# A decoder layer on eight cores: TensorE's waits gathered ahead of its short products, and the first and last tile's edges reordered

### What is the reference?

```python
xn = rms_norm(h, mix_norm)
proj = xn @ w_in + b_in      # q k v | cb cc cx | ga gc
attn = sliding_window_attention(q, k, v, sinks)   # blocks of 128, this and the previous one
conv = cb * causal_depthwise_conv(cc * cx, conv_w)
merged = sigmoid(ga) * (attn @ w_attn_branch) + sigmoid(gc) * (conv @ w_conv_branch)
h = h + merged @ w_out
hn = rms_norm(h, ffn_norm)
gate, val = split(causal_depthwise_conv(hn @ w_up, ffn_conv_w))
h = h + (silu(gate) * val) @ w_down
return rms_norm(h, final_norm)
```

### What does the change do?

On TensorE the waits of a block's scores and of `pv` are taken out of these functions (`scores_ready`, `pv_ready`) and stand ahead of `pv`; those of the first scores stand ahead of v's last 8 products. `pv` waits for v only in block 0. The waits for the attention and convolution rows stand only ahead of the first branch product.

In the head, the constants' load is split (8 columns on ACT's queue, the rest after x on SP's), VectorE's waits for the whole and for the sinks' exponentials move behind its nT, weights are issued in smaller pieces between the roots, and 3 instead of 5 `warm` products follow the last rows. Tile 1's rows (`x_rows`) are made ahead of w_out's sums, and the norm weights G1 are loaded among its x rows. In the last tile, the last subtile's second half of columns is made as two of 256; sum, product with the norm's weights and square go by parts, the final scaling is half on ScalarE and half on VectorE, and each half has its own store.

```diff
-MIX_LOADS = [(0, 1), (1, 1), (2, 2), (4, 2)] + [(i, 3) for i in range(6, 42, 3)] + [(42, 4), (46, 4)]
+MIX_LOADS = [(0, 1), (1, 1), (2, 1), (3, 1), (4, 2)] + [(i, 3) for i in range(6, 42, 3)] + [(42, 4), (46, 4)]
...
+    order.append(("dd", ntiles - 1, 3, 2))
...
-            def project(t, it):
+            def project(t, it, ready=False):
                 key = slot_use(t, it)
                 ap = weights(t, it)
-                bank_free(pe, key)
+                if not ready:
+                    bank_free(pe, key)
                 for kc in range(8):
                     ins = pe.matmul(bank(key), ap[:, kc * 128:(kc + 1) * 128], nT[:, kc, :], start=kc == 0, stop=kc == 7)
                 ins.then_inc(full(key)[0], 1)
+            def scores_ready(t, qb):
+                if qb == 0:
+                    pe.wait_ge(qk_done, 5 * t + 5)
+                    if t > 0:
+                        pe.wait_ge(kvh_done, 2 * t - 1)
+                for pc in ([1] if (t == 0 and qb == 0) else [0, 1]):
+                    for kv in range(2):
+                        bank_free(pe, ("sc", t, qb, pc, kv))
+                bank_free(pe, ("cx", t, qb))
...
             def scores(t, qb):
                 for pc in ([1] if (t == 0 and qb == 0) else [0, 1]):
-                        pe.wait_ge(qk_done, 5 * t + 5)
-                        if t > 0:
-                            pe.wait_ge(kvh_done, 2 * t - 1)
-                        bank_free(pe, key)
                         pe.matmul(bank(key), KT[kv * 64:(kv + 1) * 64, kcol:kcol + 128],
...
+            def pv_ready(t, qb):
+                pe.wait_ge(mk_done, 4 * t + qb + 1)
+                if qb == 0:
+                    pe.wait_ge(v_done, t + 1)
+                    if t > 0:
+                        pe.wait_ge(kvh_done, 2 * t)
+                for kv in range(2):
+                    bank_free(pe, ("p%d" % kv, t, qb))
...
             def pv(t, qb):
-                pe.wait_ge(mk_done, gq + 1)
-                pe.wait_ge(v_done, t + 1)
-                if t > 0:
-                    pe.wait_ge(kvh_done, 2 * t)
                     key = ("p%d" % kv, t, qb)
-                    bank_free(pe, key)
...
+            def down_last(q):
+                key = ("dd", L, 3, 1 + q)
+                bank_free(pe, key)
+                for j in range(22):
+                    ap, n = w_down(j)
+                    ins = pe.matmul(bank(key)[:, 0:256], actT[:, j, 384:512], ap[:, 512 + q * 256:768 + q * 256],
+                                    start=j == 0, stop=j == 21)
+                ins.then_inc(full(key)[0], 1)
...
-                warm((2, 2, 2, 5)[s])
+                warm((2, 2, 2, 3)[s])
...
                 for s in range(NSUB):
+                    if s == 3:
+                        scores_ready(t, 0)
                     for kc in range(8):
...
                 scores(t, 0)
                 for c in range(4):
-                    project(t, 6 + 3 * c)
+                    project(t, 6 + 3 * c, ready=True)
                         turn_attn(t, c - 1)
                     project(t, 8 + 3 * c)
+                    pv_ready(t, c)
+                    if c < 3:
+                        scores_ready(t, c + 1)
                     pv(t, c)
                     if c < 3:
                         scores(t, c + 1)
...
-                    if turned(t):
+                    if c == 0 and turned(t):
                         pe.wait_ge(at_done, n_at(t, 3))
-                    else:
+                    elif c == 0:
                         pe.wait_ge(aT_in[0], n_aT(t, 2))
                         pe.wait_ge(aT_in[1], n_aT(t, 3))
...
-                    pe.wait_ge(convT_done, 4 * t + 4)
+                    if c == 0:
+                        pe.wait_ge(convT_done, 4 * t + 4)
...
+                        if t == L and s == 3 and hh == 1:
+                            down_last(0)
+                            down_last(1)
+                        else:
+                            down(t, s, hh, range(22))
...
-            act.dma_start(out=cbf[:], in_=cbf_d).then_inc(cbf_in, 16)
-            act.dma_start(out=cst[:], in_=cst_d[:, 0:C_G1]).then_inc(cst_in, 16)
+            def square_last():
+                k = out_slot(L, 3)[0]
+                for i, (lo, hi) in enumerate(LAST_PARTS):
+                    act.wait_ge(dd_done, 8 * L + 6 + i + 1)
+                    act.wait_ge(sq_done, n_row("o", L, 1 if i == 0 else 2) + max(i - 1, 0))
+                    if i == 0:
+                        act.wait_ge(rs_done, n_row("o", L - 1, 3))
...
+                act.wait_ge(rs_done, n_row("o", L, 3))
+                act.wait_ge(gx_done, 3)
+                act.activation(out=X[:, k, 0:512], in_=tmp[0][:], func=AF.Copy, scale=rs[:, 11:12]).then_inc(la_done, 1)
+                act.wait_ge(la_done, 1)
+                act.dma_start(out=out_d[S_TOK - 128:S_TOK, 0:512], in_=X[:, k, 0:512]).then_inc(la_out, 16)
...
+            act.dma_start(out=cst[:, C_GM:C_G1], in_=cst_d[:, C_GM:C_G1]).then_inc(gm_in, 16)
...
+            def rows_last():
+                k = out_slot(L, 3)[0]
+                for i, (lo, hi) in enumerate(LAST_PARTS):
+                    key = ("dd", L, 3, i)
+                    dve.wait_ge(*full(key))
+                    dve.tensor_tensor(out=X[:, k, lo:hi], in0=bank(key)[:, 0:hi - lo], in1=X[:, k, lo:hi],
...
+                    dve.tensor_tensor(out=tmp[lo // 512][:, lo % 512:lo % 512 + hi - lo], in0=X[:, k, lo:hi], in1=G1[:, lo:hi],
...
+                dve.wait_ge(rs_done, n_row("o", L, 3))
+                dve.wait_ge(sq_done, n_row("o", L, 2) + 3)
+                dve.wait_ge(gx_done, 3)
+                dve.tensor_scalar(out=X[:, k, 512:1024], in0=tmp[1][:], scalar1=rs[:, 11:12], scalar2=0.0,
...
+            def x0_turned(s):
+                dve.wait_ge(gm_in, 16)
+                dve.wait_ge(*full(("nx", 0, s)))
+                dve.tensor_tensor(out=nT[:, :, s * 128:(s + 1) * 128],
+                                  in0=bank(("nx", 0, s)).bitcast(BF16).rearrange("p (k t) -> p k t", k=8),
...
+            for s in range(NSUB):
+                if s < 2:
+                    dve.wait_ge(rs_done, n_row("x", 0, s))
+                    dve.wait_ge(x_in[s], 16)
+                    dve.tensor_scalar(out=xsb[s][:], in0=X[:, s, :], scalar1=rs[:, s:s + 1], scalar2=0.0,
+                                      op0=ALU.mult, op1=ALU.add).then_inc(x0v_done, 1)
+                else:
+                    x0_turned(s - 2)
+            x0_turned(2)
+            x0_turned(3)
...
-            dve.wait_ge(sk_done, 2)
-            for s in range(NSUB):
-                dve.wait_ge(*full(("nx", 0, s)))
...
                 if t == 0:
                     dve.wait_ge(g1_in, 16)
+                    for s in range(NSUB):
+                        x_rows(1, s)
                 for s in range(NSUB):
-                    if t == 0 and s == 3:
-                        x_rows(1, 2)
-                        x_rows(1, 3)
                     wout(t, s)
-                    if t == 0 and s < 2:
-                        x_rows(1, s)
                     if t == L and s > 0:
                         h_rows(L, s - 1)
...
             root("x", 0, 0)
-            root("x", 0, 1)
             load_mixer(0)
             load_mixer(1)
+            load_mixer(2)
+            root("x", 0, 1)
+            load_mixer(3)
+            load_mixer(4)
             root("x", 0, 2)
-            load_mixer(2)
+            load_mixer(5)
             root("x", 0, 3)
-            for n in range(3, len(MIX_LOADS)):
+            for n in range(6, len(MIX_LOADS)):
...
-            for s in range(NSUB):
-                load_x(0, s)
+                lo = 512 if t == L and s == 3 else 0
+                sp.dma_start(out=out_d[r0:r0 + 128, lo:D], in_=X[:, k, lo:D]).then_inc(o_out[k], 16)
+            load_x(0, 0)
+            load_x(0, 1)
+            sp.dma_start(out=cbf[:], in_=cbf_d).then_inc(cbf_in, 16)
+            load_x(0, 2)
+            load_x(0, 3)
+            sp.dma_start(out=cst[:, 0:C_GM], in_=cst_d[:, 0:C_GM]).then_inc(cst_in, 16)
             for t in range(ntiles):
                 if t == 0:
                     sp.wait_ge(wm_in[-2], 16)
-                    sp.dma_start(out=G1[:], in_=cst_d[:, C_G1:C_G1 + D]).then_inc(g1_in, 16)
...
+                        if t == 0 and s == 3:
+                            sp.dma_start(out=G1[:], in_=cst_d[:, C_G1:C_G1 + D]).then_inc(g1_in, 16)
                         load_x(t + 1, s)
```

More of the change, by code:

```diff
@@ L251, in build_nc @@
         cst_in = newsem("cst_in")
+        gm_in = newsem("gm_in")
         g1_in = newsem("g1_in")
@@ L679, in scalar_program @@
                 for s in range(NSUB):
+                    if t == L and s == 3:
+                        square_last()
+                        break
                     act.wait_ge(dd_done, 8 * t + 2 * s + 2)
@@ L854, in vector_program @@
                     dve.wait_ge(h_in[k], 16 * (turn + 1))
```

(22 more changed lines are left out.)

26 lines of the change are left out of this document (16 added, 10 removed).

### Where does the old version spend its time?

The page is one execution under the profiler, slowest core; times in us unless marked ns, Lnnn a source line. Parts: engine busy times, 40 slices in busy tenths (PEclk is TensorE's granted clock), DMA queues, the critical chain, the costliest instruction groups (busy, mean ns, idle before and its releaser), DMA issues.

```text
span 1690.3 us, 28908 instructions; the slowest of 8 cores (1683.5 to 1690.3 us)
## 1 busy us (share of the span) xinstructions
PE 1668.7 (99%) x8339; PEld 766.3 (45%) x8339; DVE 959.2 (57%) x1418; ACT 688.6 (41%) x1383; POOL 530.5 (31%) x903
## 2 busy tenths in 40 slices
PE   7999999999999999999999999999999999999998
PEld 3434444444444444444444444444444444444443
DVE  2545464545546564627738647557377385574672
ACT  3434343443434343425515425345155253352451
POOL 4130413131221303234414424234144143342440
PEclk8999999999999999999999999999999999999999
DMA  8983130404050322679921120120211201201201
GB/s 155 166 202 83 41 120 11 149 7 150 14 150 14 94 69 57 132 123 214 151 63 63 26 100 1 38 88 1 64 63 26 92 9 38 88 1 51 75 1 50
DMA packets 115178, 128.49 MB, mean 76 GB/s; under 512 B 79056, under 2 KB 79312, under 8 KB 115024
## 3 DMA queue, kind: packets, MB, share of 16 engines
q1 hardware_dynamic: 99120, 95.96, 18.1%
q0 software_dynamic: 15616, 30.41, 11.4%
q10 hardware_dynamic: 288, 0.26, 0.1%
HBM read 96.21 MB, written 41.94 MB: 82 GB/s over the span
## 4 chain that ended last, share of the span: by engine, by line
PE 97%; DVE 1%; DMA 1%; issue 1%; POOL 0%; ACT 0%; SPq 0%; DVEq 0%; POOLq 0%; ACTq 0%
PE ps L533 36%; PE ps L374 27%; PE ps L436 18%; PE ps L423 6%; PE ps L505 3%; PE ps L510 3%; PE ps L386 1%; PE ps L405 1%; PE ps L473 1%; DMA s_X<-x 1%; DMA s_nT<-s_xsb 0%; DVE s_tmp L804 0%; DVE s_nT L769 0%; PE ps L415 0%; POOL s_W L872 0%
## 5 line engine op out<-in xcount | busy, mean ns | idle before, releaser
L533 PE MATMUL ps<-s_hnT,s_W 128*128 128x512 bf16 x2816 | 609.1, 379 | 0.0
L849 DVE SCALAR_TENSOR_TENSOR s_tmp<-ps,s_cst,s_tmp 128x511 f32<-128x511 f32 x704 | 478.3, 742 | 117.4 <-POOL s_tmp L989 102.1
L374 PE MATMUL ps<-s_nT,s_W 128*128 128x512 bf16 x2112 | 478.9, 382 | 5.9 <-DMA s_nT<-s_xsb 3.6
L533 PEld LDWEIGHTS ps<-s_hnT,s_W 128*128 128x128 bf16 x2816 | 275.5, 98 | 332.3
L670 ACT ACTIVATE s_tmp<-ps,s_cst 128x512 f32<-128x512 f32 x352 | 241.1, 687 | 223.8 <-PE ps L533 216.7
L374 PEld LDWEIGHTS ps<-s_nT,s_W 128*128 128x128 bf16 x2112 | 202.6, 98 | 258.5 <-issue 28.7
L981 POOL TENSOR_TENSOR s_actT<-s_tmp,s_tmp 128x512 bf16<-128x512 f32 x176 | 224.3, 1275 | 126.4 <-ACT s_tmp L657 126.1
L820 DVE TENSOR_TENSOR s_tmp<-ps,s_tmp 128x512 f32<-128x512 f32 x128 | 88.3, 691 | 193.0 <-PE ps L505 182.4
L940 POOL TENSOR_TENSOR s_mergedT<-s_tmp,s_tmp 128x512 bf16<-128x512 f32 x64 | 102.9, 1608 | 219.0 <-DVE s_tmp L820 219.0
L645 ACT ACTIVATE s_tmp<-ps,s_cst 128x512 f32<-128x512 f32 x128 | 87.0, 687 | 182.8 <-PE ps L374 182.7
L552 ACT ACTIVATE s_tmp<-s_X 128x1024 bf16<-128x1024 f32 x32 | 33.8, 1057 | 252.5 <-DVE s_X L858 252.5
(11 more groups left out here) (83 smaller groups left out, 1287.2 us busy)
## 6 DMA issues: line engine op xcount, KB each, us to landing
s_X<-x SPq DMA_DIRECT2D x32, 512.0 KB, 6.0
h<-s_X SPq DMA_DIRECT2D x32, 512.0 KB, 3.1
s_X<-h SPq DMA_DIRECT2D x32, 512.0 KB, 5.7
out<-s_X SPq DMA_DIRECT2D x32, 512.0 KB, 2.6
s_W<-wst POOLq DMA_DIRECT2D x24, 512.0 KB, 13.0
s_W<-wst POOLq DMA_DIRECT2D x12, 768.0 KB, 36.7
hn<-s_xsb SPq DMA_DIRECT2D x32, 256.0 KB, 3.1
s_W<-wres POOLq DMA_DIRECT2D x2, 1024.0 KB, 68.7
```

The source lines that it names most:

```text
L374: ins = pe.matmul(bank(key), ap[:, kc * 128:(kc + 1) * 128], nT[:, kc, :], start=kc == 0, stop=kc == 7)
L533: ins = pe.matmul(bank(key), W[:, m, kc * 128:(kc + 1) * 128], hnT[:, kc, :], start=kc == 0, stop=kc == 7)
L849: dve.scalar_tensor_tensor(out=a[:, lo:T], in0=bank(("up", t, m))[:, 0:T - lo], scalar=cc(C_FW + m * 3 + kk), in1=a[:, lo:T], op0=ALU.mult ...
```

### How fast was the old version?

| what | value |
| --- | --- |
| median of 3 runs | 1691.13 us |
| profiled execution: time, its span | 1691.85 us, 1690.3 us (core 7) |
| spans of the 8 cores | 1683.5 to 1690.3 us |
| PE busy | 1668.7 us (99%) |
| DVE, ACT, POOL busy | 57%, 41%, 31% |
| chain that ended last, PE's part | 97% |
| feed-forward products in that chain | 36% (L533) and 18% (L436) |

### What happened to the run time?

About level: a run takes 0.45% less time than it did.

The changed kernel takes 1682.76 us (median), against 1690.59 for the kernel before on the same chip: a ratio of 0.9955, with a 95% interval of 0.9940 to 0.9969. 1681.1 was predicted. In some executions the cores of one die or of both show a lower clock and take longer; the ratios and the medians of the experiments leave these out, and where hardly an execution of a kernel was free of this, the four cores that show nothing of it are compared alone. The profiled execution of the changed kernel took 1682.8 us. Its slowest core is core 4, and all cores now lie within 2.3 us of each other. The clock stands at 0.997 or 0.998 on all eight [before: rows 1].

What follows compares the result with a forecast made beforehand. TensorE's products were taken to bound the kernel nearly everywhere. 2.8 + 0.9 + 3.3 + 2.9 + 1.6 - 1.5 = 10.0 us off the profiled 1691.85 gave 1681.85, the median 0.7 below: 1681.1 us, range 1676 to 1686.5.

Steps and rivals of the forecast that it cites:

- Head, 2.8: Start of the kernel: TensorE's first product at 20.8 instead of 23.64, 2.8 us earlier; ends 2.0 and 3.4.
- Half clock in the head, 0.9: First 40 products: half of the 1.84 us lost at half clock is saved, 0.9, between 0 and 1.8.
- Gap, 3.3: Between tiles 0 and 1: TensorE's idle time falls from 3.58 to 0.3 us, 3.3 saved.
- half clock behind it, 2.9: Tile 1's 40 products after the gap: no half clock any more, 2.9 us saved, between 0 and 2.9.
- The later of the two times: Tile 1's rows: every root waits for the row ahead; four rows take 7.6 us, end at 114.
- Waits in the blocks, -1.5: Mixer blocks: hold in v delays first scores 0.47, VectorE's pace hides the scores' saving; together 1.5 us slower.
- Tail, 1.6: Last tile's end: smaller last sum and square, scaling on two engines; 1.6 us saved, between 1.0 and 2.0.
- (a): Mixer blocks: the scores' 0.29 us really comes home in 28 groups, 1671.5 us; chance 0.07.
- (b): Ahead of tile 1: gap does not close, 1.5 us of idle and half clock stay, 1685.2 us; chance 0.15.
- (e): Head: not shortened, because x rows come later beside the weights, 1684.8 us; chance 0.07.
- (c): Mixer blocks: nothing is won back, 0.8 us lost in seven tiles, 1685.2 us; chance 0.08.
- (d): Tiles 1 to 7: idle ahead of `pv` brings half clock once per tile, 20 us, 1701; chance 0.03.

Runs made afterwards that it cites:

- blocks_undone: The changed kernel with TensorE's waits in the blocks put back where they were before: 1679.83 us, ratio 0.9933 to the kernel before.
- rows_alone: The kernel before with only tile 1's four rows made ahead of w_out's sums (G1's load not moved): 1685.15 us, ratio 0.9966.
- blocks_alone: The kernel before with only the change's placement of TensorE's waits in the mixer blocks: 1693.72 us, ratio 1.0016.
- v_behind: The changed kernel with the first scores' waits behind v's last 8 products instead of ahead: 1679.16 us, ratio 0.9930 to the kernel before.
- best_again: Rerun of the changed kernel plus v's waits behind v, early exponential table, cc in first scores' bank, roots ahead of loads: 1671.8 us, ratio 0.9889.
- bank_ring: The changed kernel with cc of blocks 1 to 3 in the bank of its block's first scores: 1680.72 us, ratio 0.9940 to the kernel before.

### Why was the prediction right, and where it was not?

The time came within 1.7 us. The profiled execution gained 9.0 us where 10.0 were forecast; the other 0.7 is the distance between this execution and the median, which I took over from the kernel before and which is nearly nothing in the change (1682.8 and 1682.76). That the sum is so near is in part luck, as two of its terms were off by 1 and 2 us in opposite directions.

- **Head, 2.8.** Measured 2.73 from slowest core to slowest core (23.64 to 20.91). The last root ended at 16.5, for which I had 16.6, and the cast, the turn and the step behind it are in the rows as derived. Ahead of it the chain is another one. POOL did not run through from its first root: it waited 1.18 us for the second square, whose rows of x landed only at about 10.3. The first root ended 0.6 us sooner (8.26) and the six load issues took 4.3 us instead of 4.9, which made up for it. So this term is right in part by luck, and the other cores began between 18.4 and 20.5.
- **Half clock in the head, 0.9.** Too small for the slowest core. The first products took 8.58 where 10.48 had stood, so 1.9. Halving the loss was a guess between ends, and the outer end was right. But these are two different cores. On five cores of the change, which begin before 20 us, half clock lasts past the first product, and from it to v they take 8.8 to 9.2 us, against 8.41 on core 4.
- **Gap, 3.3, and half clock behind it, 2.9.** The gap fell from 3.58 to 0.41, 3.2 saved, and the 40 products from 11.49 to 8.65, 2.8 saved. The later of the two times, with each root waiting for a row, is what happened: rows 1.93 apart, for which I had 1.9. From the first row's start to the last one's end that is 3 x 1.93 + 1.28 = 7.1 us, not the 7.6 that I wrote; the end at 114 goes with 7.1. The trace agrees with the rule of the Trainium skill's page SBUF — State Buffer (SBUF: two separate sides) that the prediction cites: a root took 1.46 us beside a row and 0.55 in the head.
- **Waits in the blocks, -1.5.** This is the step that failed: measured, it is about 3 us. The hold in v (0.47 predicted, 0.45 measured), the scores' 0.54 and VectorE's 6.55 (measured 6.54) were right. But I let the last block win 0.2 back, gave tile 7 nothing to lose and let tile 0 lose 0.1. The value products of block 3 came at 25.83 as before, since the wait that ended last was the cc product's bank wait for convT and not the mask. Tiles 1 to 6 lost 2.7 together. Tile 7 lost 0.7, but 0.24 of that is not owed to the waits, as blocks_undone has it too. Tile 0 did not lose, it gained 0.2. I had expected tiles 2 to 6 to be 0 to 0.4 us longer each, and they are 0.3 to 0.8 longer. The mechanism was right in direction, and named the wrong wait.
- **Tail, 1.6.** Measured 1.76. But the last 44 products of 256 columns took 0.2 us more than the 22 of 512 had, 4.91 against 4.75, where I had said that they cost the same.

Gains of 2.7 + 1.9 + 3.2 + 2.8 + 1.8 and 0.2 in tile 0, less 2.7, 0.7 and 0.2, are 9.0 us, which is the difference of the two spans (1690.3 and 1681.3). The head and the tail have no run of their own. Together they are what parts rows_alone from blocks_undone, 5.3 us by the medians and 5.6 by the ratios; the terms above give 6.2, less the 0.24 of tile 7. How it divides between them is read from the rows alone.

Of the rivals, (a) fell with blocks_alone; (b) and (e) did not occur. (c) had the mechanism right, nothing won back, but its 0.8 us per tile was nearly twice what the hold costs. (d), the clock, did not occur: it stayed at 1.00 from tile 1 on through all mixer tiles, with 0.15 to 0.6 us of idle in each block. The Trainium skill's page TensorE: Matmul & The Clock Gate (A second HAM failure mode: psum-queue depth-cycling) tells of a kernel in which such short idle moments made the clock swing; in this trace they did not.

What stays open: a stretch of 0.3 to 0.4 us that VectorE loses in single blocks, on all cores alike, in tiles 5, 6 and 7 of the change and in tiles 0, 2, 3 and 6 of the kernel before. In v_behind, blocks_undone and best_again it stands ahead of the same three operations as in the change. VectorE's instructions come in the same order in all four, while TensorE's waits and the times differ, so it goes with the place in VectorE's program. That it moved into tile 7 fits the 0.24 us above. No run was made for its cause.

### What carries over to other kernels?

Gathering waits ahead of short products pays only on an engine that sets the pace, and the place they are hoisted to can be dearer than the one they leave: price the hold itself, and put it where nobody's chain starts behind it. When an engine follows another's pace, look for the last of all waits, bank waits among them, before saying which block wins something back; a release that is 1.0 us old when the work starts held it only if the waits handled behind it fill that time. In blocks 1 and 2 here eight of them filled 0.9 us, so the mask stood only 0.1 us under the bank wait. Long idle times before a dense stretch can cost twice, once as idle and once by the clock behind them: with 3.6 us of idle they did so on five cores of eight, with 0.7 or less on none.

### What did the hardware show beside it?

Waits that passed one directly behind the other on TensorE's queue stood 0.106 us apart (bank_ring, 232.07 to 232.82), so eight of them behind the last release are 0.8 us. Where products were still queued ahead, they cost nothing: v_behind has eight such waits from 213.44 on, beside v's products, and its first scores come as early as before (1.88). An ACT_TABLE_LOAD stood behind the semaphore wait of the activation that needs it, so in each of tiles 1 to 7 it put 1.28 us into the chain to the first mask, though ScalarE had been idle for 1.85 us ahead of it, as the timeline of ScalarE in the change shows:

```profile
214.44 0.69 ACT L675 ACTIVATE s_KT<-ps,s_cst 128x512 bf16<-128x512 f32 x1 [1.04 <-PE ps L382]
216.98 1.28 ACT L627 ACT_TABLE_LOAD   x1 [1.85 <-PE ps L401]
```

And the stretch named above, on VectorE in tile 5 of the change; ahead of the same operation in tile 2 stood 0.17:

```profile
502.85 0.75 DVE L895 SCALAR_TENSOR_TENSOR s_AC<-ps,s_cst,s_tmp 128x512 bf16<-128x512 f32 x1 [0.53 <-DVE s_tmp L889]
```
